# Layer 0 of a two-layer decoder step: earlier release of PSUM banks, one set of weight buffers for two blocks, states turned through eight banks

## The diff under test

1. In `entry`, ScalarE increments `W.free[0]`, the semaphore by which TensorE may write bank group 0, before it makes the high parts of the states and before its 13 loads of gains, no longer after both.
2. The weight buffers `W` and their semaphores serve `entry` and `qkv_products`; the first pair of query weights is loaded, copied and split at the end of `entry`. The low part of that pair is made by VectorE.
3. States: eight banks, copies by VectorE and ScalarE in turn, each into a place of its own in the buffer that later holds cached windows, eight joint stores where there were 35. ScalarE issues the stores of values after its copies. The next block moves the new rows and waits for the stores ahead of its first own store.

```diff
@@ entry, sync
             load_weight_pairs(sp, W, KD, CC, w_cols(w, CONV_CH), w_cols(w, 0), there=1)
+            for j in range(2):
+                W.load(sp, j, CC + 1, KD, wk[:, :, 2 * CONV_CH + j * P:2 * CONV_CH + (j + 1) * P])
             sp.wait_ge(lines_out, 64)
@@ entry, scalar
             act.activation(rstd, rstd, ACT.Exp, scale=-0.5).then_inc(rstd_ready, 1)
+            act.sem_inc(W.free[0], 1)
             for k in range(KD):
...
-            act.sem_inc(W.free[0], 1)
             for i in range(CC):
-                if i + 1 < CC:
-                    W.high(act, 0, i + 2, KD)
+                W.high(act, 0, i + 2, KD)
                 act.wait_ge(W.product[0], i + 2)
                 act.wait_ge(W.free[1], i + 1)
                 act.activation(by3(gate), slot(S, 0), ACT.Sigmoid).then_inc(W.free[0], 1)
-                if i + 1 < CC:
-                    W.high(act, 1, i + 2, KD)
+                W.high(act, 1, i + 2, KD)
@@ entry, vector
             for c in range(CC):
-                if c + 1 < CC:
-                    for j in range(2):
-                        W.low(dve, j, c + 2, KD)
+                for j in range(2):
+                    W.low(dve, j, c + 2, KD)
                 dve.wait_ge(W.product[1], c + 2)
@@ qkv_products (W is given; its counts go on from BEFORE = CC)
-        W = Weights(nc, ctx, "qk")
-            load_weight_pairs(sp, W, KD, QK_PAIRS + V_PAIRS, *w_pairs(w, 2 * CONV_CH))
+            load_weight_pairs(sp, W, KD, QK_PAIRS + V_PAIRS, *w_pairs(w, 2 * CONV_CH), before=BEFORE, there=1)
-            multiply_pairs(pe, S, W, KD, 1, S.h)
+            multiply_pairs(pe, S, W, KD, 1, S.h, before=BEFORE)
-            for j in range(2):
-                act.sem_inc(W.free[j], 1)
-                W.high(act, j, 1, KD)
-            with pool.Fori(1, QK_PAIRS + V_PAIRS + 1) as n:
+            with pool.Fori(BEFORE + 2, BEFORE + QK_PAIRS + V_PAIRS + 1) as n:
@@ states
+class FirstStates:
+    SLOTS = 8
...
+    def tensor(self, pe):
+        for i, (tiles, n, dst) in enumerate(self.jobs):          # 18 jobs, 68 tiles
+            if i >= self.SLOTS:
+                pe.wait_ge(self.by_act if i % 2 else self.by_dve, (i - self.SLOTS) // 2 + 1)
+            for f, tile in enumerate(tiles):
+                last = pe.transpose(self.S.ps[0:n, i % self.SLOTS * BANK + f * P:i % self.SLOTS * BANK + (f + 1) * P], tile, self.S.ident[:, :])
+            last.then_inc(self.turned, 1)
+    def vector(self, dve):
+        for i in range(0, len(self.jobs), 2):
+            dve.wait_ge(self.turned, i + 1)
+            dve.tensor_copy(*self.turn_of(i)).then_inc(self.by_dve, 1)
+    def scalar(self, act):
+        for i in range(1, len(self.jobs), 2):
+            act.wait_ge(self.turned, i + 1)
+            act.activation(*self.turn_of(i), ACT.Copy).then_inc(self.by_act, 1)
+        act.dma_start(self.v_rows.rearrange("t (g x) -> t g x", g=3), self.v_new[:, :, :]).then_inc(self.rows_in, 16)
+        act.wait_ge(self.S.v_blocks, 16 * 2 * QT)
+        for dst, src in self.values():                           # 3 stores
+            act.dma_start(dst, src).then_inc(self.stored, 16)
+    def sync(self, sp):
+        for jobs, outs in self.stores:                           # after jobs 9, 12, 14, 18
+            self.wait_copied(sp, jobs)
+            for dst, src in outs:                                # 5 stores
+                sp.dma_start(dst, src).then_inc(self.stored, 16)
+            if jobs == 9:
+                jobs, dst, src = self.new_keys
+                self.wait_copied(sp, jobs)
+                sp.dma_start(dst, src).then_inc(self.rows_in, 16)
+    def move_new_rows(self, sp):                                 # 6 small DRAM to DRAM moves
+        sp.wait_ge(self.rows_in, 32)
...
@@ dilated_prompt, sync
+            states.move_new_rows(sp)
+            states.wait_stored(sp)
             for i, (g, b) in enumerate(blocks):
                 sp.wait_ge(sums_copied, i + 1)
...
+            states.wait_new_rows(sp)
```

More of the change, by code:

```diff
@@ L635, in copy_cache, with qkv_products @@
                   cache[n, old - keep:old].rearrange("t a h d -> t (a h d)")).then_inc(out, 16)
-def qkv_products(nc, S, uT, taps, yT, vS, v_new):
+def qkv_products(nc, S, W, uT, taps, yT, vS, v_new):
     with ExitStack() as ctx:
-        W = Weights(nc, ctx, "qk")
         conv_bias = ctx.enter_context(nc.sbuf_tensor("conv_bias", [P, CC], F32))
@@ L651, in qkv_products @@
         QK_PAIRS, V_PAIRS = 6, 3
+        BEFORE = CC
         norms = QueryKeyNorms(nc, S, ctx, vS, 2 * QK_PAIRS)
@@ L673, in _ @@
                 for j in range(2):
-                    multiply_one(pe, S, W, j, i, S.h)
+                    multiply_one(pe, S, W, j, i + BEFORE, S.h)
                     pe.wait_ge(norms.logged, i * 2 + (j - 1))
                     norms.sum_squares(pe, i * 2 + (j - 1), 1 - j, norms.spare)
-            multiply_one(pe, S, W, 0, QK_PAIRS - 1, S.h)
+            multiply_one(pe, S, W, 0, QK_PAIRS - 1 + BEFORE, S.h)
             pe.wait_ge(norms.logged, last - 2)
             norms.sum_squares(pe, last - 2, 1, norms.spare)
-            multiply_one(pe, S, W, 1, QK_PAIRS - 1, S.h)
-            pe.wait_ge(W.free[0], QK_PAIRS + 1)
+            multiply_one(pe, S, W, 1, QK_PAIRS - 1 + BEFORE, S.h)
+            pe.wait_ge(W.free[0], QK_PAIRS + BEFORE + 1)
             norms.sum_squares(pe, last - 1, 0, norms.sums(last - 1))
@@ L686, in beside_values @@
                 if n == 1:
-                    pe.wait_ge(W.free[1], QK_PAIRS + 1)
+                    pe.wait_ge(W.free[1], QK_PAIRS + BEFORE + 1)
                     norms.sum_squares(pe, last, 1, norms.sums(last))
                     norms.sum_new(pe)
-            value_products(pe, S, W, vps, v_product, v_kept, V_PAIRS, QK_PAIRS, token_order, after=beside_values)
+            value_products(pe, S, W, vps, v_product, v_kept, V_PAIRS, QK_PAIRS + BEFORE, token_order, after=beside_values)
         @block.scalar
         def _(act):
-            for j in range(2):
-                act.sem_inc(W.free[j], 1)
-                W.high(act, j, 1, KD)
             for u in range(2 * QK_PAIRS):
                 i, j = divmod(u, 2)
-                act.wait_ge(W.product[j], i + 2)
+                act.wait_ge(W.product[j], i + BEFORE + 2)
                 act.activation(S.qk[:, u, :].rearrange("p (c t) -> p c t", c=3), slot(S, j), ACT.Copy).then_inc(W.free[j], 1)
-                W.high(act, j, i + 2, KD)
+                W.high(act, j, i + BEFORE + 2, KD)
                 for g, n in (divmod(2 * u, N_SEQ), divmod(2 * u + 1, N_SEQ)):
                     copy_cache(act, S, g, n, cache_out)
-                act.wait_ge(W.free[j], i + 2)
+                act.wait_ge(W.free[j], i + BEFORE + 2)
                 norms.square(act, u)
@@ L715, in beside_values @@
                     act.wait_ge(norms.scaled, 2 * QK_PAIRS)
-            keep_values(act, W, vps, lambda g, b: vS[:, g, b, :] if b < QT else v_new[:, g, :], v_product, v_kept, V_PAIRS, QK_PAIRS, after=beside_values)
+            keep_values(act, W, vps, lambda g, b: vS[:, g, b, :] if b < QT else v_new[:, g, :], v_product, v_kept, V_PAIRS, QK_PAIRS + BEFORE, after=beside_values)
             act.wait_ge(cache_out, 16 * 3 * N_SEQ)
@@ L720, in _ @@
         def _(pool):
-            for j in range(2):
-                pool.sem_inc(W.lo_made[j], 1)
-            with pool.Fori(1, QK_PAIRS + V_PAIRS + 1) as n:
+            with pool.Fori(BEFORE + 2, BEFORE + QK_PAIRS + V_PAIRS + 1) as n:
                 for j in range(2):
@@ L918, in _ @@
             act.wait_ge(rows_out, 16 * len(direct))
[L921 to L950, removed]
@@ new lines, with __init__, values, turn_of @@
+class FirstStates:
+    SLOTS = 8
+    def __init__(self, nc, S, uT, vS, v_new, k_rows, v_rows, cached):
+        self.S, self.k_rows, self.v_rows, self.v_new, self.vS = S, k_rows, v_rows, v_new, vS
+        self.turned, self.by_dve, self.by_act = add_sems(nc, "states_turned", "states_by_dve", "states_by_act")
+        self.rows_in, self.stored, self.new_rows = add_sems(nc, "new_rows_in", "states_stored", "new_rows_out")
+        at = lambda first, n: cached.kv[:, first:first + n]
+        qk = lambda f, t: S.qk[:, 6 + f, t * P:(t + 1) * P]
+        last = lambda first: [uT[:, c, first:first + HIST] for c in range(CC)]
+        self.jobs = [(last(U_PROMPT - HIST), HIST, at(0, 512))]
+        self.jobs += [(last(U_PROMPT + n * U_SEQ + L_NEW), HIST, at(512 + n * 512, 512)) for n in range(N_SEQ)]
+        self.jobs += [([S.qk[:, 6 + f, SEQ:T] for f in fs], TS, at(4608 + fs[0] * P, len(fs) * P)) for fs in ((0, 1, 2, 3), (4, 5))]
+        self.jobs += [([qk(0, QT - 1), qk(1, QT - 1)], P, at(5376, 256))]
+        self.jobs += [([qk(2 + f, t) for t in (u, u + 1) for f in range(2)], P, at(5632 + (u - 4) * 256, 512)) for u in (4, 6)]
+        self.jobs += [([qk(4 + f, t) for t in (u, u + 1) for f in range(2)], P, at(6656 + u * 256, 512)) for u in (0, 2, 4, 6)]
```

(59 more changed lines are left out.)

## The computation

```
h = rmsnorm(x, norm_mix[0])
a_lin, a_gate, q, k, v = split_cols(h @ w_in, AB_SPLITS)      # 512, 512, 768, 768, 768
a_out, conv_st = conv_module(a_lin * jax.nn.sigmoid(a_gate), conv_hist, conv_w, conv_b, ln_g, ln_b)
q, k = rmsnorm(q, qn), rmsnorm(k, kn)
...
# per group g: dilated window attention of the prompt and of the samples;
# states returned: last 30 GLU rows (conv_st), last k and v rows of each window
st = jnp.stack([k[:, :, hs], v[:, :, hs]], axis=2)[:, -min(window, l_len):]
```

## Baseline

| | |
|---|---|
| time, median of 3 runs | 3480.56 us (3479.82 to 3484.65) |
| span of the profiled execution | 3474.6 us |
| TensorE busy | 3067.6 us (88%) |
| VectorE busy | 1680.5 us (48%) |
| ScalarE busy | 912.6 us (26%) |
| mean granted TensorE clock | 0.917 |
| stage: entry | 0 to 166 us |
| stage: query, key and value products | 166 to 442 us |
| stage: states and new rows | 442 to 470 us |
| stage: prompt attention of layer 0 | 470 to 566 us |

### One profiled run, no edit

The page is one execution under the profiler, slowest core; times in us unless marked ns, Lnnn a source line. Parts: engine busy times, 40 slices in busy tenths (PEclk is TensorE's granted clock), DMA queues, the critical chain, the costliest instruction groups (busy, mean ns, idle before and its releaser), DMA issues. The chain is left out here.

```text
span 3474.6 us, 48158 instructions
## 1 busy us (share of the span) xinstructions
PE 3067.6 (88%) x19729; PEld 2821.2 (81%) x19729; DVE 1680.5 (48%) x2392; ACT 912.6 (26%) x1421; POOL 142.0 (4%) x100
## 2 busy tenths in 40 slices
PE   6899879799999999986998453779879999999998
PEld 5898856599999999983998343645649999999998
DVE  3299444643313323426998695555334332332332
ACT  3145235332211111223111412246313320111110
POOL 0022100000000000000221000000110000000000
PEclk8999989899999999996999555889879999999999
DMA  4338145211111111121110001050542111111112
GB/s 142 109 114 278 52 134 176 96 52 42 48 42 48 39 50 44 42 78 32 49 42 19 8 2 46 4 171 13 190 171 68 47 45 45 43 46 45 48 40 71
DMA packets 277879, 246.38 MB, mean 71 GB/s; under 512 B 29553, under 2 KB 252754, under 8 KB 275674
## 3 DMA queue, kind: packets, MB, share of 16 engines
q1 hardware_dynamic: 263701, 198.94, 19.0%
q10 hardware_dynamic: 10054, 32.66, 2.7%
q0 software_dynamic: 4000, 13.11, 1.0%
HBM read 216.09 MB, written 62.44 MB: 80 GB/s over the span
## 5 line engine op out<-in xcount | busy, mean ns | idle before, releaser
L234 PE MATMUL ps<-h_given,w_parts_given 128*128 128x352 f32 x6048 | 979.8, 323 | 0.0
L234 PEld LDWEIGHTS ps<-h_given,w_parts_given 128*128 128x128 f32 x6048 | 979.0, 188 | 0.0
L234 PE MATMUL ps<-hidden_ffn,w_parts_given 128*128 128x352 f32 x4176 | 683.2, 325 | 21.0 <-DVE w_parts_given L210 21.0
L234 PEld LDWEIGHTS ps<-hidden_ffn,w_parts_given 128*128 128x128 f32 x4176 | 681.4, 189 | 22.0 <-issue 21.9
L210 DVE TENSOR_TENSOR w_parts_given<-w_given,w_parts_given 128x1024 fp32r<-128x1024 f32 (+2 forms) x154 | 181.9, 1181 | 626.2 <-ACT w_parts_given L206 626.2
L206 ACT ACTIVATE w_parts_given<-w_given 128x1024 fp32r<-128x1024 f32 (+2 forms) x154 | 158.0, 1026 | 913.4 <-PE ps L234 869.0
L1779 DVE TENSOR_TENSOR home<-home,ps 128x1056 f32<-128x1056 f32 (+1 forms) x64 | 80.2, 1254 | 429.7 <-PE ps L234 405.7
L234 PE MATMUL ps<-h_given,w_parts_cd 128*128 128x352 f32 x1152 | 188.6, 326 | 10.4 <-POOL w_parts_cd L210 10.4
L234 PEld LDWEIGHTS ps<-h_given,w_parts_cd 128*128 128x128 f32 x1152 | 188.3, 190 | 10.5 <-issue 10.5
L2234 DVE MATCH_REPLACE8 work<-best,work 128x1024 f32<-128x1024 f32 (+2 forms) x192 | 165.4, 864 | 0.0
L2227 DVE MAX8 best<-work 128x8 f32<-128x1024 f32 (+2 forms) x192 | 154.8, 865 | 0.0
(11 more groups left out here) (416 smaller groups left out, 3448.2 us busy)
## 6 DMA issues: line engine op xcount, KB each, us to landing
w_given<-in_w_ffn_gate SPq DMA_DIRECT2D x44, 512.0 KB, 3.9
w_given<-in_w_ffn_up SPq DMA_DIRECT2D x44, 512.0 KB, 3.9
kv_early<-in_cache_dsa_kv SPq DMA_DIRECT2D x60, 256.0 KB, 3.8
w_given<-in_w_ffn_down SPq DMA_DIRECT2D x32, 448.0 KB, 3.8
w_cd<-in_w_in_cd SPq DMA_DIRECT2D x20, 512.0 KB, 4.0
w_qk<-in_w_in_ab SPq DMA_DIRECT2D x18, 512.0 KB, 4.1
x_spill<-home SPq DMA_DIRECT2D x2, 4224.0 KB, 13.6
home<-x_spill SPq DMA_DIRECT2D x2, 4224.0 KB
```

The costliest lines, as they stand in the source:

```text
L234: last = pe.matmul(S.ps[:, j * 1536 + at:j * 1536 + at + size], w[:, k, j, :], x[:, k, t:t + size], start=k == 0 and n == 0, stop=k == kt ...
```

## Expected

In the stretch touched, TensorE was taken to set the time while it has work; the change removes its idle time at three borders: 16 + 5 + 13 = 34 us, giving 3446 us, range 3434 to 3460.

## Timing with the edit

Run time went down by 1.0%.

The changed kernel takes 3444.43 us (median of 4 runs, 3442.36 to 3450.73), the kernel before beside it 3480.19 us: a ratio of 0.9899, 95% interval 0.9885 to 0.9913. That is 0.8 to 1.0%, or 27 to 36 us between the medians.

A forecast was written before the change was run, and what follows sets the result against it.

The forecast's parts named there:

- first GLU product: Start of the GLU block: released early, the product follows the state parts at about 2.5 us a tile; 14 to 18 us saved.
- border to the query products: GLU to queries and keys: with shared buffers the first weight pair is ready at the border; 7 less 2, 5 us saved.
- block of states: From 442.45 us to first attention scores: of 28 us, 12 to 18 remain; 11 to 15 saved, 13 in the sum.
- The first half: GLU to queries and keys: 7 us taken as gained with the first weight pair ready, before the deduction for the convolution.
- the 2: GLU to queries and keys: 2 us deducted because VectorE's convolution, awaited by the key norms, starts later relative to TensorE.
- nothing further on takes this back: After the states: stores' landing is awaited ahead of the first partial-row store, four row buffers cover it; no loss expected.

The follow-up runs named there:

- second profiled execution of the changed kernel: The changed kernel itself run once more with nothing altered, beside the kernel before: 3448.73 us (3444.89 to 3456.05), ratio 0.9922.

## Afterwards

### Why the prediction was right, and which term of it was wrong

**The whole.** The prediction added 16 us for the first GLU product, 5 for the border to the query products and 13 for the block of states: 34 us, 3446 us. Measured were 3444.43 us, and up to the first attention scores of layer 0 the trace shows 31.7 us. The main cause of the gain is two waits of TensorE that are no longer there: 17.4 us ahead of the first GLU product, and 15.5 us in the block of states, 13 of which are lost again if the block waits for its stores and new rows to land. That the total comes so close is in part luck: the trace has 17.4, -1.2 and 15.5 us, so that a term that is 6 us too high is set off by two that are 4 too low together, and single executions of the changed kernel lie 8 to 11 us apart.

**The first GLU product: right, in mechanism and size.** It was to follow the parts of the states tile by tile and bring 14 to 18 us. The product started at 44.57 instead of 66.31 us and the GLU block ended 17.4 us earlier. With the release alone put back behind the small loads the first scores came 15.4 us later and the kernel took 3467.87 us, so nothing behind it eats this gain. The parts set the pace, as forecast at about 2.5 us a tile: the third tile's matmuls started at 49.52 us and the fourth's at 52.04, and nine matmuls took 1.71 us and then waited 0.81.

**The border to the query products: the term of 5 us was wrong; it is about 0.** Sharing the weight buffers was to start the query products 7 us earlier, "less 2 because the convolution on VectorE, which the key norms wait for, now starts later relative to TensorE". The first half held: TensorE's start after the last GLU transposes moved from 11.78 to 4.94 us, 6.84. The step that failed is the 2. The mechanism named there is the one at work, but it takes 5 to 8 us: from the first query product to the states the kernel took 267.33 us before and 275.32 and 272.39 in two executions after.

The traces show who sets the pace. In the four executions that share the buffers and scale the keys where they were scaled before, the third product of values starts 181.1 to 181.2 us after the convolution's first step on VectorE, and 183.4 to 185.2 after TensorE's first query product. In the kernel before it starts 180.8 us after TensorE's first query product, and 188.1 after the convolution's first step. So TensorE sets the pace before the change and VectorE after it. TensorE's start had moved up against the convolution by 11.3 us: before, VectorE began 7.3 us ahead of TensorE (167.83 against 175.12), after it 4.0 us behind (154.86 against 150.89). Part of that is the change's own doing, and was left out of the size. VectorE now makes the low parts of the first query pair ahead of its last GLU tile, which it starts 2.5 us after the start of the last transposes, not 0.2 (148.44 and 145.95 us, before 163.54 and 163.34). And the broadcast copies of the bias lines are issued one pair of products later and are still running at the border (DMA share 1.04 from 146 to 150 us); the small load of the convolution's bias behind them took 2.76 to 4.51 us of VectorE's waiting instead of 2.37. In all, the third product of values came only 2.5 to 4.2 us earlier, counted from the last GLU transposes, and 2.4 to 3.7 us of that went behind it, at a lower clock: the first 120 matmuls took 16.86 us instead of 14.39, at a granted clock of 0.83 over them (336 to 353 us), against 1.00 over those before (356 to 370 us). That the gap is the reason for the lower clock is likely and not shown; with separate buffers again and no such gap the same stretch was once 1.6 us longer too.

What shows the mechanism: with each block given its own weight buffers again, and no other change, TensorE started 6.55 us later, waited 1.24 instead of 6.55 us among the values, and was level at the states (426.49 against 426.21 us). With the buffers shared and the scaling of queries and keys two taps earlier in VectorE's queue, no work removed, the states started at 417.40 us and the kernel took 3439.87 us. With separate buffers and the earlier scaling, they started at 425.48. So the earlier border is worth 7.5 us if VectorE scales early, and next to nothing where it does not.

**The states: right in what remains, 13 predicted and 15.5 measured, with half of the reason left unsaid.** The prediction counted VectorE's wait for stage slots, copies on two engines and transposes, and let 12 to 18 us of the 28 remain: 9 or 15 for turning, by the clock, and 3 behind it. That came out at the low end: 9.3 us for turning and 3.3 behind it, 12.60. Its own bounds, 12 to 17, make 11 to 16 us saved; it wrote 11 to 15. It did not price the wait for landing that ended the block. With eight banks, two copying engines and joint stores all kept, and only the waits for landing put back into the block, the stretch took 25.57 us: 2.5 less than before. The other 13 us need both halves of the change: turning in 9.3 us, where it took 19.2 before, and leaving the block while stores and rows are still under way. By the code, stage slots that are used again force the wait, and places of their own for every tile make it possible to leave; no run kept the slots and moved the wait, so the shares of the two are open.

**That nothing further on takes this back: right, but for about 1 us.** The stores end while the first block of the attention runs: SyncE issues the first partial-row store 10.2 us after the first scores (449.02 and 438.81), before the change it was 9.3 us (479.81 and 470.52). The attention took 94.34 us, before the change 92.91; with the waits for landing back in the block of states it took 94.92, so the late stores are hardly the reason.

### What to carry to other kernels

Time that is freed for one engine at a border is worth only the slack of whoever must answer it later: before counting it, follow the next queue that the engine waits for, and see by how much that one starts earlier too. Here VectorE, which the page shows 49% busy, took back a whole border because its scaling of each key tile stood two taps too late in its queue; with the scaling moved, the kernel took 3439.87 us. The 49% hides the stage: between 200 and 339 us of the kernel before, VectorE is busy 139.00 of 139 us. And where a block ends with a wait for stores, faster work inside it shows only once the block can be left before they land: here turning the tiles 10 us faster brought 2.5 us with the wait in the block, and 15.5 with the wait moved into the next block's queue.

### What was not expected of the hardware

**The granted clock can stay low through a busy stretch.** In the second profiled execution of the changed kernel the attention stage ran for its last 35 us or so at the lower of TensorE's two levels. Its windows (us, PE busy, PEld busy, DVE, ACT, POOL, granted clock, DMA share, GB/s):

```profile
505.00:535.00 30.00, 29.85 (x155) 25.73 (x153) 12.86 (x22) 16.19 (x73) 0.00 (x0) 0.51 0.53 169
```

The same window of the first profiled execution:

```profile
505.00:535.00 30.00, 26.09 (x188) 21.14 (x184) 15.01 (x26) 20.36 (x90) 0.00 (x0) 0.96 0.58 190
```

The same code is granted 0.51, 1.2 GHz, in one execution and 0.96 in the other, and 155 matmuls take the place of 188. From 500 to 505 us both were granted 1.00, with TensorE busy for 4.61 and 5.00 us. From the first scores to the last copy of sums (540.60 and 533.15 us) the stage took 103.61 us instead of 94.34, and that execution took 3456.05 us where another took 3444.89. Differences between kernels that are smaller than this are better read from the timeline of the stage than from medians.

**VectorE and GpSimd hold each other up.** A convolution step of 32 elements takes VectorE 0.25 us, and 2.37 while GpSimd splits weights (the 1,024-element steps between them keep their 1.27 us); the split of two weight tiles takes GpSimd 6.81 us beside the convolution and 4.64 without it:

```profile
353.74 0.25 DVE L733 SCALAR_TENSOR_TENSOR yT<-uT,taps,yT 128x32 f32<-128x32 f32 x1
...
354.08 6.81 POOL L210 TENSOR_TENSOR w_parts_ab<-w_ab,w_parts_ab 128x1024 fp32r<-128x1024 f32 x2 [40.25 <-ACT w_parts_ab L768]
...
355.10 2.37 DVE L733 SCALAR_TENSOR_TENSOR yT<-uT,taps,yT 128x32 f32<-128x32 f32 x1
...
389.99 4.64 POOL L210 TENSOR_TENSOR w_parts_ab<-w_ab,w_parts_ab 128x1024 fp32r<-128x1024 f32 x2 [29.09 <-ACT w_parts_ab L768]
```

The Trainium skill, "SBUF — State Buffer", section "Who interferes with whom", says that a VectorE instruction with two inputs in SBUF contends with a GpSimd instruction that reads SBUF; by that, the trace agrees, with 2.37 us against 0.25.

**Issuing a small move took up to twice as long while the DMA engines were full.** The six moves of new rows took SyncE 1.22 to 1.39 us each to issue, at a DMA share of 1.05 (442 to 445 us), and 0.64 to 0.79 us before the change, at a share of 0.11. A full share is not the whole account: in the second execution one of the six took 0.71 us at a share of 0.93. What it cost is small, as the moves are issued beside the first block of the attention: the first partial-row store came 0.9 us later after the first scores than before the change.
